# Moving the down-weight loads of a mixture of experts from SyncE's DMA queue to ScalarE's

## The edit

From the third expert on (e = 2 to 30) the down tiles are issued by ScalarE, each right behind `aT_out` of the expert before, e - 1, and still behind the wait for the down product that read the slots last. SyncE issues the up tiles, the first two experts' down tiles, and those of the last expert. The last pass of ScalarE's loop is written out behind it, so that it can load down(30) and not down(31). The helpers `down_source`, `second_odd` and `down_load` move up one level and take the engine as an argument.

```diff
+        def down_load(eng, i, e, k, odd, free_first):
+            if free_first:
+
+                eng.wait_ge(down_used, (i - 2) * DOWN + k + 1)
+            src = down_source(e, k)
+            if not odd:
+                eng.dma_start(expert_slot(M, UP + k).rearrange("p (k n) -> p k n", k=4), src).then_inc(down_here[k], 16)
+                return
+            if k == 0:
+                eng.dma_start(M["ahead"][:, :].rearrange("p (k n) -> p k n", k=4), src).then_inc(odd_here[0], 16)
+                return
+            for n in range(2):
+                second_odd(eng, e, n)
...
@@ on_sync, one_round
                         for k in range(UP):
                             up_load_freed(i0 + e, e, k, True)
-                        for k in range(DOWN):
-                            down_load(i0 + e, e, k, odd, True)
                 for e in range(E - 2, E):
                     for k in range(UP):
                         up_load_freed(i0 + e, e, k, True)
-                for k in range(DOWN):
-                    down_load(i0 + E - 2, E - 2, k, False, True)
                 for k in range(DOWN):
                     last_load(i0 + E - 1, k)
...
@@ on_scalar, one_round
-                with act.Fori(0, PAIRS - 1) as p:
+                with act.Fori(0, PAIRS - 2) as p:
                     i = i0 + p * 2 + 1
                     sigmoid(i)
                     gather_out(r * PAIRS + p + 1, 0)
                     aT_out(i)
+                    for k in range(DOWN):
+                        down_load(act, i + 1, act.snap(p * 2 + 2), k, False, True)
                     gather_out(r * PAIRS + p + 1, 1)
                     sigmoid(i + 1)
                     aT_out(i + 1)
+                    for k in range(DOWN):
+                        down_load(act, i + 2, act.snap(p * 2 + 3), k, True, True)
+                i = i0 + E - 3
+                sigmoid(i)
+                gather_out(r * PAIRS + PAIRS - 1, 0)
+                aT_out(i)
+                for k in range(DOWN):
+                    down_load(act, i + 1, E - 2, k, False, True)
+                gather_out(r * PAIRS + PAIRS - 1, 1)
+                sigmoid(i + 1)
+                aT_out(i + 1)
                 i = i0 + E - 1
```

More of the change, by code:

```diff
@@ L1395, in experts, with down_source, second_odd @@
         M["aside"]["low_bias"] = low_bias
+        def down_source(e, k):
+            return A["w_mlp2"][0, bass.ds(e, 1), 4 * P * k:4 * P * (k + 1), :].rearrange("o (p k) n -> p (o k) n", k=4)
+        def second_odd(eng, e, n):
+            piece = (M["kv"], M["kept"])[n]
+            eng.dma_start(piece[:, :].rearrange("p (k n) -> p k n", k=2), down_source(e, 1)[:, 2 * n:2 * n + 2, :]).then_inc(odd_here[1], 16)
+        def down_load(eng, i, e, k, odd, free_first):
[10 more added lines that the diff above has]
+                second_odd(eng, e, n)
         def on_sync(sp):
@@ L1402, in up_load_freed @@
                 up_load(sp, M, A, e, k)
[L1404 to L1419, removed]
             def last_load(i, k):
@@ L1424, in last_load @@
                 sp.dma_start(expert_slot(M, k).rearrange("p (k n) -> p k n", k=4), down_source(E - 1, k)).then_inc(last_here[k], 16)
-            def second_odd(e, n):
-                piece = (M["kv"], M["kept"])[n]
-                sp.dma_start(piece[:, :].rearrange("p (k n) -> p k n", k=2), down_source(e, 1)[:, 2 * n:2 * n + 2, :]).then_inc(odd_here[1], 16)
             def raw_free(n):
@@ L1437, in first_slots_early @@
                 sp.dma_start(M["later"][:, :], A["table_later"]).then_inc(row_here, 16)
-                down_load(1, 1, 0, True, False)
+                down_load(sp, 1, 1, 0, True, False)
                 raw_free(1)
-                second_odd(1, 0)
+                second_odd(sp, 1, 0)
                 raw_free(3)
@@ L1445, in first_slots_early @@
                 for k in range(DOWN):
-                    down_load(0, 0, k, False, False)
+                    down_load(sp, 0, 0, k, False, False)
                 sp.wait_ge(full, jobs.full("lg1"))
                 sp.wait_ge(bias_ready, 1)
-                second_odd(1, 1)
+                second_odd(sp, 1, 1)
             def one_round(r):
@@ L1458, in one_round @@
                         for k in range(DOWN):
-                            down_load(i0 + odd, odd, k, odd, True)
+                            down_load(sp, i0 + odd, odd, k, odd, True)
                 else:
@@ L1513, in on_scalar, with gather_out @@
             flag = []
-            def gather_out(pairs, part):
+            def gather_out(pairs, part, first_of_all=False):
                 act.wait_ge(gathered, pairs * 2 + part + 1)
-                if isinstance(pairs, int):
+                if first_of_all:
                     act.wait_ge(mixed["freed_by_dve"], mixed["fcol"])
-                src = gathered_bank(part, isinstance(pairs, int))
+                src = gathered_bank(part, first_of_all)
                 for k in range(4):
@@ L1537, in one_round @@
                 i0 = r * E
-                gather_out(r * PAIRS, 0)
-                gather_out(r * PAIRS, 1)
+                gather_out(r * PAIRS, 0, isinstance(r, int))
+                gather_out(r * PAIRS, 1, isinstance(r, int))
                 sigmoid(i0)
```

## The program it belongs to

```python
def expert_block(args):
    xb, e = args
    u = xb @ w1[e] + b1[e]                      # w_mlp1: 32 x (1024, 1024)
    glu = jnp.minimum(u[:, ::2], SWIGLU_LIMIT)
    lin = jnp.clip(u[:, 1::2], -SWIGLU_LIMIT, SWIGLU_LIMIT)
    a = glu * jax.nn.sigmoid(SWIGLU_ALPHA * glu) * (lin + 1.0)
    return a @ w2[e] + b2[e]                    # w_mlp2: 32 x (1024 -> 512 in, 1024 out)
...
y = jnp.zeros((T + 1, D), jnp.float32).at[row_tok].add(yb.astype(jnp.float32) * row_gate[:, None])
return y[:T].reshape(B, S, D)
```

## Where the time went without the edit

| what | value |
|---|---|
| median of 3 runs | 1880.47 us (1880.15 to 1880.67) |
| the profiled execution, its own time | 1880.95 us |
| its span | 1879.2 us |
| TensorE matmuls busy | 1799.8 us (96%) |
| VectorE, ScalarE busy | 773.2 us, 571.8 us |
| read from HBM | 590.26 MB, 315 GB/s over the span |
| one up tile into `shared`, issue to landing | 22.0 us (median of 98) |

### Its profile

How to read it: one execution, slowest core, us unless ns; L and a number is a source line. 1 busy time by engine, 2 the same in 40 slices (tenths; PEclk the granted TensorE clock), 3 DMA queues, 4 the chain that set the end, 5 groups by cost and what they waited for, 6 DMA issues and landing times.

```text
span 1879.2 us, 24262 instructions
## 1 busy us (share of the span) xinstructions
PE 1799.8 (96%) x9774; PEld 1137.3 (61%) x9774; DVE 773.2 (41%) x1146; ACT 571.8 (30%) x913; POOL 16.5 (1%) x33
## 2 busy tenths in 40 slices
PE   7999999999999999989999999999999999999998
PEld 4799888733333333333333333337988888978886
DVE  3767655512112112121121111216676656676665
ACT  4444554410001100011000110005655545545552
POOL 0000001000000000000000000000000000000000
PEclk9999999999999999999999999999999999999999
DMA  9976755899999999999999999999356556336542
GB/s 353 328 249 226 246 198 189 316 427 426 431 431 430 431 430 430 429 431 429 430 431 429 432 430 430 431 430 341 134 180 199 182 202 202 121 105 205 197 170 100
DMA packets 155690, 592.39 MB, mean 315 GB/s; under 512 B 6735, under 2 KB 85775, under 8 KB 129120
## 3 DMA queue, kind: packets, MB, share of 16 engines
q1 hardware_dynamic: 153104, 582.90, 78.8%
q0 software_dynamic: 2512, 8.45, 1.4%
HBM read 590.26 MB, written 1.07 MB: 315 GB/s over the span
## 4 chain that ended last, share of the span: by engine, by line
PE 79%; DMA 15%; DVE 3%; ACT 2%; issue 1%; SPq 0%; DVEq 0%; ACTq 0%
PE psum L1781 18%; DMA expert_ring<-in_w_mlp_dram 13%; PE psum L426 9%; PE psum L1799 8%; PE psum L392 7%; PE psum L394 7%; PE psum L393 7%; PE psum L425 4%; PE psum L1765 4%; PE psum L410 2%; PE psum L1819 2%; PE psum L411 2%; PE psum L412 2%; DMA mixer_ring<-in_w_in_dram 1%; ACT expert_arena L1524 1%
## 5 line engine op out<-in xcount | busy, mean ns | idle before, releaser
L1781 PE MATMUL psum<-shared,expert_arena 128*64 128x512 f32 x1536 | 341.9, 597 | 18.9 <-DMA shared<-in_w_mlp_dram 18.9
L1627 DVE TENSOR_SCALAR expert_arena<-psum 128x512 f32<-128x512 f32 x32 | 22.1, 691 | 579.9 <-PE psum L1781 579.9
L1781 PEld LDWEIGHTS psum<-shared,expert_arena 128*64 128x64 f32 x1536 | 106.0, 137 | 238.6 <-issue 202.2
L426 PE MATMUL psum<-layer_x_parts,layer_w_hi 128*128 128x512 f32 x704 | 240.5, 396 | 0.4 <-DVE layer_x_parts L2131 0.4
L1530 ACT ACTIVATE expert_arena<-expert_arena 128x512 f32<-128x512 f32 x32 | 20.1, 629 | 559.4 <-DVE expert_arena L1627 559.4
L425 PE MATMUL psum<-layer_x_parts,layer_w_lo 128*128 128x256 f32 x616 | 171.8, 279 | 0.0
L353 DVE TENSOR_TENSOR mixer_w_lo<-mixer_ring,mixer_w_hi 128x1024 fp32r<-128x1024 f32 x96 | 116.3, 1222 | 88.7 <-ACT mixer_w_hi L348 88.1
L353 DVE TENSOR_TENSOR layer_w_lo<-slots_ahead,layer_w_hi 128x1024 fp32r<-128x1024 f32 x96 | 116.8, 1223 | 85.1 <-ACT layer_w_hi L348 85.1
L348 ACT CAST mixer_w_hi<-mixer_ring 128x1024 fp32r<-128x1024 f32 x96 | 100.0, 1048 | 151.6 <-PE psum L394 80.4
L426 PEld LDWEIGHTS psum<-layer_x_parts,layer_w_hi 128*128 128x128 f32 x704 | 125.8, 188 | 24.6 <-DVE layer_x_parts L2131 0.8
L392 PE MATMUL psum<-layer_w_hi,layer_x_parts 128*128 128x512 f32 (+1 forms) x368 | 134.2, 365 | 1.0 <-DVE layer_x_parts L2131 1.0
(11 more groups left out here) (324 smaller groups left out, 2630.2 us busy)
## 6 DMA issues: line engine op xcount, KB each, us to landing
shared<-in_w_mlp_dram SPq DMA_DIRECT2D x98, 2048.0 KB, 22.0
expert_ring<-in_w_mlp_dram SPq DMA_DIRECT2D x64, 2048.0 KB, 25.0
mixer_ring<-in_w_in_dram SPq DMA_DIRECT2D x38, 1024.0 KB, 7.0
slots_ahead<-in_w_mlp_dram SPq DMA_DIRECT2D x15, 2048.0 KB, 25.7
mixer_ring<-in_w_ada_dram SPq DMA_DIRECT2D x22, 1024.0 KB, 6.2
slots_ahead<-in_w_ffn_in_dram SPq DMA_DIRECT2D x22, 1024.0 KB, 5.0
memory_kv<-in_w_mlp_dram SPq DMA_DIRECT2D x15, 1024.0 KB, 24.7
kept<-in_w_mlp_dram SPq DMA_DIRECT2D x15, 1024.0 KB, 26.7
```

The lines of the kernel that those rows point to most:

```text
L426: last = self.nc.tensor.matmul(out, hi, both[:, k].rearrange("p h s -> p (h s)"), start=k == 0, stop=k == KC - 1)
L1781: last = nc.tensor.matmul(U[CAP * h:CAP * h + CAP, N * n:N * n + N], xg[:, k, j, :], expert_slot(M, k // 2)[:, at:at + N], start=False, st ...
```

## Forecast, written ahead of the run

The prediction took DMA bandwidth in the expert stage as the bound. Down tiles landing ahead of the last awaited up tile gave +8 us, less a little for a smoother rate, so +7 us: 1887.5 us, range 1879 to 1893.

## Timing with the edit

Change in run time: +0.6%.

The change makes the kernel slower: 1891.47 us (median of 5 runs, 1890.35 to 1894.45) against 1880.47 us, a ratio of 1.006 with a 95% interval of 1.0049 to 1.0071. The profiled execution has a span of 1890.7 us, 11.5 us more than before.

The account below looks back on a forecast made before the run.

Parts of the forecast that it names:

- Bandwidth as the bound: Expert stage: DMA bandwidth is the bound, 430 GB/s at a DMA share of 1.01; the change removes no byte.
- the 1% more of it: Expert stage: queues overlap each other's gaps at tile borders, 8 us off over 850 us, about 1873 us; faster 0.12.
- for a smoother rate: Sum of the forecast: a little taken off +8 us for a smoother DMA rate, giving +7 us.
- The size of the shift at the last wait: Expert 29: with evenly sharing queues, 6.6 to 9.75 us of down(29)'s 9.75 us lands before up(29) is complete.
- I expect no idle DMA: Expert stage: queued up tiles keep DMA busy until ScalarE's copy, within 16 us of the last up tile's landing.
- The estimate of 19.5 us of queued up tiles: Expert stage: four up tiles are 19.5 us of DMA work, covering the later issue of the down tiles.
- Paid once at the end: Steady stage costs nothing; from 1224.43 TensorE runs without a wait, shifted by what landed ahead of the last awaited up tile.

## Looking back

### Why the prediction was right, and what it missed

The prediction was 1887.5 us, with 1879 to 1893 and 0.70 on slower; measured were 1891.47 us, 11.0 us over the kernel before (interval of the ratio 1.0049 to 1.0071).

**The main cause.** The expert stage is bound by DMA bandwidth, and the change lets bytes that TensorE doesn't need yet go ahead of bytes it waits for. In one queue the down tiles of an expert landed behind its up tiles. With the down tiles in a second queue both move at once: in the 16 us between the issue of expert 29's down tiles and the landing of its last up tile, the second queue moved 2.60 MB beside the first one's 4.29 MB. Expert 29 is the last for which TensorE waits; all behind it is TensorE's own pace, so its lateness there is the kernel's. In the profile it is late by 11.4 us: 6.8 us by bytes ahead (2.92 MB at 430 GB/s, 2.60 MB of them expert 29's down tiles), 1.7 us by bytes that the DMA engines lagged behind, 2.9 us by TensorE's clock. Moving the down tiles of experts 29 and 30 alone to ScalarE's queue made the kernel before slower by the same amount (1891.59 us, ratio 1.0057). Holding back expert 29's down tiles in ScalarE's queue until its up tiles had landed, with those of expert 30 back on SyncE's, gave 1885.66 us, the same as taking both experts back to SyncE's queue (1885.63 us). So it is the order of landing that costs, not the queue or ScalarE's issue. The Trainium skill, in "DMA: Bandwidth & Descriptors", section "Queues, rings and completion order", says that each DMA engine goes round the queues that have work for it, packet by packet. The trace agrees for the stretch from 1204.9 to 1213.4, with tiles under way in both queues all the time: 143 packets each.

```profile
q1 hardware_dynamic: 143, 2.08, 57.2%
q10 hardware_dynamic: 143, 1.58, 43.6%
```

**Bandwidth as the bound: right.** 430 GB/s and a DMA share of 1.01 in the long stretch, before and after. The second queue brought no more bandwidth, and the 1% more of it by which the prediction saw a faster kernel did not come. The Trainium skill, in "DMA: Bandwidth & Descriptors", section "Issuing engines are not separate DMA queues", says that transfers issued from different engines run on the same 16 DMA engines and that issuing from several saves the time of the issue alone. The trace agrees: the rate didn't move, and a DMA issue took 0.33 us on SyncE and 0.34 us on ScalarE. The prediction took something off its sum "for a smoother rate"; there was nothing to take.

**The size of the shift at the last wait: close, in part by luck.** The prediction had the last up tile later by what lands of expert 29's down tiles ahead of it, 6.6 to 9.75 us if the queues share evenly, and used 8 us; how it comes to 6.6 it doesn't say. The tile came 8.54 us later. But only 2.60 MB of those down tiles went ahead, 6.0 us, less than the lower end. The queues did not share evenly at first: from 1197.2 to 1204.9 the second one moved 1.02 MB beside 2.21 MB. Another 0.32 MB ahead and the lag of 1.7 us, neither in the prediction, made up the rest. How many bytes got ahead went with how early the down tiles were issued. With those of experts 29 and 30 alone on ScalarE's queue they were issued 9.6 us earlier, at 1187.59 in place of 1197.19, as TensorE was not late yet; 4.06 MB of them went ahead, nothing lagged, and the tile came 8.75 us late.

**"I expect no idle DMA": wrong at one place.** It held in the steady stage, where the lag behind the kernel before grew by 0.08 MB in 765 us. It failed at the start of the experts, where the first down tiles that ScalarE issues come at 412.04, behind the transposes, and SyncE had issued them at 405.56 in the kernel before. The stretch from 412 to 416, first after, then before:

```profile
412.00:416.00 4.00, 3.10 (x23) 2.50 (x24) 0.94 (x3) 2.23 (x7) 0.00 (x0) 1.00 0.88 336
```
```profile
412.00:416.00 4.00, 3.51 (x24) 2.65 (x24) 0.57 (x3) 2.23 (x7) 0.00 (x0) 1.00 1.02 438
```

336 GB/s in place of 438 for 4 us are 0.41 MB, about 1 us of the stage. The estimate of 19.5 us of queued up tiles was that of the steady stage; here the last up tile ahead of them had been issued at 401.96 and landed 13.2 us later, so little was left to move. Over the 64 us from 376 to 440 the six kernels in which ScalarE issues expert 2's down tiles moved 26.69 to 26.89 MB, the two in which SyncE issues them 27.20 and 27.23: the gap costs 0.3 to 0.5 MB, about 1 us, every time. When the down tiles of the last seven experts went back to SyncE's queue, which undoes the order at the end but not this gap, the time was 1882.83 us, ratio 1.0010 (1.0001 to 1.0019), and in its profile expert 29 was 1.07 us late. The gap is not all of that: that execution had started the stage 0.42 MB ahead, so by 1204.9 us it was level with the kernel before (455.23 and 455.27 MB), and its last up tile still came later. What makes up that remainder stays open. The rest of the lag of the changed kernel, 0.20 MB, was there at 376 us, before any moved tile was issued, and is within the spread between executions.

**A term was missing: the clock.** The prediction counted the wait and put nothing for the speed of the matmuls behind it. It also took 1 us off for the smoother rate. Its time, 1887.5 us, came out 4.0 us short. Before, TensorE waited 0.84 to 1.24 us for each of three up tiles of expert 29, and the sixteen matmuls of each tile took 3.65 us. In the profile after, it waits once, 3.28 us, and the sixteen matmuls behind take 6.53 us in place of 3.65 us. The granted clock of the stretches just before and during these matmuls:

```profile
1200.00:1213.40 13.40, 10.18 (x48) 3.16 (x44) 0.00 (x0) 0.00 (x0) 0.00 (x0) 0.96 1.01 433
1213.40:1220.00 6.60, 6.54 (x17) 1.81 (x17) 0.00 (x0) 0.00 (x0) 0.00 (x0) 0.55 1.01 432
```

0.55 is close to the lower of the two levels, 1.2 of 2.4 GHz, for nearly all of these 6.6 us. So the 2.9 us are the clock's in this execution. That the length of the wait decides it is not shown. The fall comes with long waits, but not with each of them. The eight profiles have 17 waits of 3.26 to 3.31 us for the last up tile of an expert: 14 were followed by 5.00 to 6.66 us for its sixteen matmuls, three by 3.65 us. A shorter wait can be followed by slow matmuls and a long one by fast ones, as in these two, with the last seven experts' down tiles put back, and with expert 29's held until its up tiles had landed:

```profile
567.10 5.35 PE L1801 MATMUL psum<-expert_ring,expert_arena 128*64 128x512 f32 x16 [2.04 <-DMA expert_ring<-in_w_mlp_dram]
```
```profile
743.57 3.65 PE L1802 MATMUL psum<-expert_ring,expert_arena 128*64 128x512 f32 x16 [3.28 <-DMA expert_ring<-in_w_mlp_dram]
```

So the clock's share differs from one execution to the next. Two runs put more matmuls into this last wait: with six the kernel took 1889.60 us (ratio 1.0043, 1.0029 to 1.0057), with twelve 1891.34 us (ratio 1.0057, 1.0043 to 1.0071), and the sixteen matmuls behind took 3.65 us in both profiles. They do not settle it, as in both the tile had landed 1.5 us after TensorE was ready for it.

**"Paid once at the end": right for the time, too simple as a picture.** The kernel's time does shift once, and each expert in the steady stage takes as long as before. But TensorE is late all through the stage, not only at expert 29: 7.9 us at the last up tile of the odd expert for which the kernel before waits at 736.56, 7.9 us at the end of expert 27's up product, 11.4 us at expert 29's. The first of these in the profile after:

```profile
744.42 3.65 PE L1790 MATMUL psum<-expert_ring,expert_arena 128*64 128x512 f32 x16 [1.44 <-DMA expert_ring<-in_w_mlp_dram]
```

What counts is how late it is at the last expert for which it waits. With the down tiles of experts 29 and 30 alone put back, the kernel took 1885.63 us, not the 1882.5 us I then expected: expert 27 was 10.9 us late in that run's profile, and the two experts behind it, which TensorE ran in 54.55 us where the kernel before took 58.47 us, returned 3.9 us of it. With seven experts put back, all was returned but 1 to 2 us (1.0 us in the profile, 2.1 us by the medians).

### What to carry to other kernels

Where DMA bandwidth is the bound, the order of landing is a resource: one queue keeps it as the program wrote it, a second queue mixes what is urgent with what is not, at the same total rate. Price such a change at the last wait of the stage, not by the time from issue to landing, which fell here from 22.0 to 16.5 us while the kernel became slower. And look at how long the waits get: behind one wait of 3.3 us TensorE's clock cost another 2.9 us in the profile, and behind the waits of 0.8 to 1.3 us of the kernel before it cost nothing.

### What the runs showed of the hardware

- Two queues on the same DMA engines moved 4.29 MB and 2.60 MB in the same 16.2 us, 62.0% and 37.5% of the engines' time: not halves. In the last 8.5 us of it, 143 packets each, but 2.08 and 1.58 MB, as the packets were not of one size.
- The clock's fall behind a wait differs from wait to wait. In the kernel after, a wait of 3.28 us was followed by 16 matmuls of 6.53 us in all at expert 29 and of 5.30 us at expert 25, and one of 3.85 us, early in the stage, by 3.65 us. In the kernel with seven experts put back a wait of 2.04 us was followed by 5.35 us.
- One more matmul of 128x256 in fp32, put into a wait, took 0.45 us (5.45 us for twelve), where I had counted 0.27 us.
- ScalarE's DMA issue stands in the trace 0.22 us after the start of the copy in front of it (1197.19 against 1196.97), and not after its end (0.58 us later): the issue did not wait for the copy.
